# Reordering the transposes, copies and fillers inside the gated-recurrence loop of a fused three-layer transformer kernel

## The diff under test

The same operations are done in another order inside the loop; no arithmetic, buffer or transfer is added or removed. On TensorE the filler now comes straight after each level, ahead of the key transposes, the key-value products and the latent norms; the levels at which the transposes and products come are moved, and the mean square of head pair 0 moves into the last level. On ScalarE all of `latent_in` comes at the end of each level (before, at levels 11 to 13 it came ahead of the next exponentials), and the copies of the value rows (`rows_in("hi")`) come behind the root of the query norm. On VectorE `states`, `carried` and `sums` move to other levels, the last `states` from behind the loop to level 12.

```diff
@@ TensorE
             for n in range(STEPS):
                 now[0] = n
                 level(n)
-                if n in (2, 5, 10, 13):
-                    key_values((2, 5, 10, 13).index(n))
+                fill(FILL[n], 1 if n < 9 else 2)
+                if n in (0, 4, 8, 10):
+                    keys_turned((0, 4, 8, 10).index(n))
+                if n in (3, 5, 9, 11):
+                    key_values((3, 5, 9, 11).index(n))
                 if n == 2:
                     norm(f"q{l}", [gnt[:, 1, :], qtmp], 1)
                 if n == 4:
...
                 if n == UNIT_LEVELS:
                     recurrence_out(0)
-                fill(FILL[n], 1 if n < 9 else 2)
-                if n in (0, 3, 8, 11):
-                    keys_turned((0, 3, 8, 11).index(n))
+                if n == STEPS - 1:
+                    pe.wait_ge(*T.at("states", NH - 1, l))
+                    mean_square("h", 0, PT, gnt[:, 0, :])
 
             def recurrence_ends():
-                pe.wait_ge(*T.at("states", NH - 1, l))
-                mean_square("h", 0, PT, gnt[:, 0, :])
                 recurrence_out(1)
@@ ScalarE
                 if lv in (1, 2, 3):
                     level_copy(n - 1)
-                if n > STEPS - 4:
-                    latent_in(n - 1)
                 if n + 1 < STEPS:
                     exps(n + 1)
...
-                if n in (1, 4, 9, 12):
-                    keys_kept((1, 4, 9, 12).index(n))
+                if n in (1, 5, 9, 11):
+                    keys_kept((1, 5, 9, 11).index(n))
...
-                if done_at["hi", l] == n - 1:
-                    rows_in("hi", hi)
                 if n == 2:
                     root(OB[:, :], "ms", f"q{l}")
...
+                if done_at["hi", l] == n - 1:
+                    rows_in("hi", hi)
                 if done_at["rv", l] == n - 1:
                     rows_in("rv", rv)
-                if n <= STEPS - 4:
-                    latent_in(n - 1)
+                latent_in(n - 1)
@@ VectorE
-                if n in (3, 6, 11):
-                    states((3, 6, 11).index(n))
-                if n in (3, 8, 10):
-                    carried((3, 8, 10).index(n) + 1)
-                if n in (1, 2):
-                    sums(n + 1)
+                if n in (4, 6, 10, 12):
+                    states((4, 6, 10, 12).index(n))
+                if n in (2, 7, 10):
+                    carried((2, 7, 10).index(n) + 1)
+                if n in (2, 3):
+                    sums(n)
...
             masked(STEPS - 1)
-            states(NH - 1)
             rstd_first(PT[:, :], ("h", 0, l))
```

## The computation

```python
for l in range(DEPTH_2):                       # 2
    h = h + 0.5 * swiglu(rmsnorm_2(h, ffn1_norm[l]), ...)
    z = rmsnorm_2(h, mix_norm[l]) @ w_in[l]
    (c_q, c_kv, k_pe, z_u, z_v, hq, hf, hi, hg, rq, rk, rv, rg) = jnp.split(z, ...)
    y_a = mla_mixer(c_q, c_kv, k_pe, ...)      # latent attention
    y_b = spatial_gating_mixer(z_u, z_v, ...)
    y_c = hgrn2_mixer(hq, hf, hi, hg, lb_all[l], hg_norm[l])
    y_d = retention_mixer(rq, rk, rv, rg, ...)
    h = h + jnp.concatenate([y_a, y_b, y_c, y_d], axis=-1) @ w_out[l]
...
# hgrn2_mixer, per chunk of tokens, 4 heads of key width 128 and value width 64
    b = jnp.cumsum(gt, axis=2)                 # gt = log of the forget gate
    scores = einsum('bhtk,bhtsk,bhsk->bhts', qt, exp(b_t - b_s, causal), kt)
    o = scores @ vt + (qt * exp(b)) @ state
    state = exp(b_last) * state + (kt * exp(b_last - b))^T @ vt
```

## Baseline

| | |
|---|---|
| median of 3 runs | 3042.32 us (3041.55 to 3043.87) |
| the profiled execution | 3043.87 us, span 3042.5 us |
| TensorE busy (PE) | 3000.0 us, 99% |
| VectorE (DVE) | 1416.5 us, 47% |
| ScalarE (ACT) | 718.5 us, 24% |
| GpSimd (POOL) | 2203.5 us, 72% |
| TensorE in the chain that ended last | 86% |
| granted clock, whole span | 0.996 |

### One profiled run, no edit

One profiled execution on the slowest core, in us unless ns is written; L12 is line 12 of the kernel. 1 busy time (PEld: TensorE's weight loads), 2 busy tenths in 40 slices (PEclk: granted clock), 3 DMA queues, 4 the chain that ended last, 5 costly groups with the idle time before them and its releaser, 6 DMA issues.

```text
span 3042.5 us, 39262 instructions
## 1 busy us (share of the span) xinstructions
PE 3000.0 (99%) x14942; PEld 2431.7 (80%) x14942; DVE 1416.5 (47%) x2113; ACT 718.5 (24%) x1386; POOL 2203.5 (72%) x2524
## 2 busy tenths in 40 slices
PE   9999999999999999999999999999999999999998
PEld 7776777888888888877788888888888877888887
DVE  5467556777156421466732212622213677422214
ACT  3433222222021110344411101311002344111003
POOL 6665668988788777764487777877777554877775
PEclk9999999999999999999999999999999999999999
DMA  5222223333333332322133333333333221333332
GB/s 166 75 69 62 76 80 90 98 97 97 102 95 104 97 97 97 97 52 60 56 97 97 98 104 96 92 98 97 98 97 97 63 55 49 104 97 95 105 97 86
DMA packets 468149, 272.90 MB, mean 90 GB/s; under 512 B 21065, under 2 KB 463057, under 8 KB 467961
## 3 DMA queue, kind: packets, MB, share of 16 engines
q1 hardware_dynamic: 466632, 267.75, 29.9%
q10 hardware_dynamic: 1328, 2.64, 0.3%
HBM read 268.21 MB, written 2.12 MB: 89 GB/s over the span
## 4 chain that ended last, share of the span: by engine, by line
PE 86%; DVE 3%; ACT 2%; issue 0%; DVEq 0%; ACTq 0%
PE bank L715 17%; PE bank L716 17%; PE bank L724 17%; PE bank L1251 7%; PE bank L1243 7%; PE bank L1244 7%; PE bank L845 1%; PE bank L837 1%; PE bank L838 1%; PE bank L762 1%; PE bank L763 1%; DVE arena L2384 1%; PE bank L767 1%; PE bank L1096 1%; PE bank L863 1%; PE bank L864 1%
## 5 line engine op out<-in xcount | busy, mean ns | idle before, releaser
L672 POOL TENSOR_TENSOR wl<-raw,wh 128x256 fp32r<-128x256 f32 x2016 | 1640.8, 845 | 268.8 <-PE bank L724 178.2
L665 POOL TENSOR_SCALAR wh<-raw 128x1024 fp32r<-128x1024 f32 x504 | 566.5, 1124 | 549.8 <-PE bank L716 165.1
L715 PE MATMUL bank<-xh,wh 128*128 128x512 f32 x1552 | 611.2, 394 | 0.0
L716 PE MATMUL bank<-xl,wh 128*128 128x512 f32 x1552 | 604.5, 390 | 0.0
L2384 DVE TENSOR_TENSOR arena<-bank,nrm 128x512 f32<-128x512 f32 (+1 forms) x237 | 152.5, 683 | 542.2 <-PE bank L724 540.7
L724 PE MATMUL bank<-xh,wl 128*128 128x512 f32 x1552 | 390.6, 391 | 0.0
L2384 DVE TENSOR_TENSOR arena<-arena 128x512 f32<-128x512 f32 (+2 forms) x324 | 330.9, 1027 | 76.9 <-ACT arena L2128 12.7
L715 PEld LDWEIGHTS bank<-xh,wh 128*128 128x128 f32 x1552 | 292.0, 188 | 62.8 <-issue 2.1
L724 PEld LDWEIGHTS bank<-xh,wl 128*128 128x128 f32 x1552 | 289.9, 188 | 64.6 <-issue 4.6
L716 PEld LDWEIGHTS bank<-xl,wh 128*128 128x128 f32 x1552 | 291.8, 188 | 60.4 <-issue 1.2
L715 PE MATMUL bank<-arena_rounded,wh 128*128 128x512 f32 x816 | 319.0, 391 | 1.0 <-DVE arena L2384 1.0
(11 more groups left out here) (377 smaller groups left out, 4101.7 us busy)
## 6 DMA issues: line engine op xcount, KB each, us to landing
raw<-in_ffn_w_gate SPq DMA_DIRECT2D x176, 256.0 KB, 3.1
raw<-in_ffn_w_up SPq DMA_DIRECT2D x176, 256.0 KB, 3.1
raw<-in_ffn_w_down SPq DMA_DIRECT2D x176, 256.0 KB, 2.9
raw<-in_w_in SPq DMA_DIRECT2D x158, 256.0 KB, 3.1
raw<-in_w_up SPq DMA_DIRECT2D x88, 256.0 KB, 3.1
raw<-in_w_gate SPq DMA_DIRECT2D x64, 256.0 KB, 3.0
raw<-in_w_out SPq DMA_DIRECT2D x48, 256.0 KB, 3.0
raw<-in_w_down SPq DMA_DIRECT2D x44, 256.0 KB, 2.9
```

The lines of the kernel that those rows point to most:

```text
L665: pool.tensor_scalar(wh[:, s, :], raw[:, s, :], 1.0, 0.0, ALU.mult, ALU.add).then_inc(split, 1)
L672: ins = pool.tensor_tensor(wl[:, s, c], raw[:, s, c], wh[:, s, c].bitcast(F32), ALU.subtract)
L715: pe.matmul(psum, cols(wh, i), xhi, start=(i == 0), stop=False)
L716: ins = pe.matmul(psum, cols(wh, i), xlo, start=False, stop=False)
```

## A guess before measuring

TensorE, busy 99% of the span, was taken to set the end, so only its idle time in the loop counts. 3.8 us a layer lost, 7.6 for two, gave 3050 us, range 3043 to 3055.

## Timing with the edit

The edit cost 1.0% of the run time.

| | before | after |
|---|---|---|
| median | 3041.55 us (3038.54 to 3043.87, 5 runs) | 3072.75 us (3072.25 to 3074.03, 5 runs) |
| ratio | | 1.0104 (95% interval 1.0089 to 1.0118) |
| span of the profiled execution | 3042.5 us | 3070.0 us |
| TensorE busy | 3000.0 us | 3000.6 us |
| granted clock, whole span | 0.996 | 0.990 |

The change makes the kernel 31 us slower, 1.0%. TensorE is busy for the same time, so nearly all of the 27.5 us by which the profiled span grew is idle time of TensorE: 42.5 us before, 69.4 us after (span less busy). The two profiled executions took 3043.87 and 3071.3 us, so the spans differ by less than the medians do.

The account below looks back on a forecast made before the run.

Parts of the forecast that it names:

- Nothing to win in the middle of the loop: Middle of the fourteen-level loop: TensorE has no gap to win there, so the change was counted as 0, within 1 us.
- The latent values start 5.0 us later, or up to 5.5: End of loop: copies behind level 12's exponentials start the values 5.0 us later; states(2) ahead of a mask adds up to 0.5.
- 3.8 us a layer in sum for the end of the loop: End of loop, net loss: 5.0 us and up to 0.5 more, less 1.2, 0.3 and 0.2 us coming back.
- the wait at level 12: End of loop: TensorE's 1.22 us wait for a mask at level 12 goes away, giving back 1.2 us a layer.
- up to 0.5 us: End of loop: DVE's states(2), 0.8 us, stands ahead of the mask that releases level 11, costing up to 0.5 us more.
- Levels 2 and 3 within 1 us of nothing: Early loop: level 2's 1.54 us wait for the value rows mostly moves to level 3; counted 0, within 1 us.
- The clock moves this by 1 to 2 us a layer either way: End of loop: the gap grows to 7 us, the granted clock behind it falls to 0.69; 1 to 2 us a layer either way.

## Afterwards

### Why the prediction missed: it read the end of the loop and took the middle for safe

The forecast was 3050 us, 8 us slower; measured were 3072.75 us, 31 us slower (1.04%). The direction was right, the size was not.

**Main cause.** Two moves at level 7, one on TensorE and one on VectorE, work on each other. TensorE now does the first output product of the recurrence behind the filler of that level, about 5.6 us, and VectorE now makes the third head's decayed queries at level 7, ahead of the query norm and of the scaled pair for level 8. VectorE's operation overwrites the queries that TensorE's product reads, so it must wait for it. VectorE stood still for 13.5 us, then worked off 7.7 us with TensorE waiting 7.9 us for level 8 in the first layer and 8.3 in the second. These two moves alone, put into the kernel before, made it 0.67% slower (ratio 1.0067, 1.0051 to 1.0084), which is about two thirds of the whole 1.04%. With these two undone and ScalarE's latent copies put back ahead of the exponentials as well, the ratio was 1.0004 (0.9995 to 1.0013): the three moves are the whole loss. Of the two, TensorE's costs much even without VectorE's: with the decayed queries back at level 8 and the copies back, but the output product still behind the filler, the kernel was 0.49% slower (1.0034 to 1.0064). Level 8 then no longer waited for VectorE, but VectorE still stood 4.68 us for the product, and TensorE waited later, 2.95 us at the latent keys against 1.27 before. VectorE's move without TensorE's was measured only together with the copies' move (1.0084).

**Nothing to win in the middle of the loop, counted as 0 within 1 us.** This is the step that failed: the middle cost 7.9 and 8.3 us of waiting at level 8 in the two layers. It looked at what TensorE could gain there and was right that there was none: in the kernel before, TensorE was busy in all 48 us from 1312 to 1360. But no gap on the bottleneck says nothing about how much delay the engines behind it can take. The prediction did not follow the moved VectorE operation to the semaphore that it waits for, nor note that the product that raises this semaphore had itself gone behind the filler. The wait was plain in the code: it names the output product of head pair 0 for heads 2 and 3.

**The latent values start 5.0 us later, or up to 5.5.** Right in mechanism and size. Their wait grew from 2.24 to 7.59 us, 5.35 us a layer, because the copies stand behind exponentials that need level 11. With the copies put back ahead of the exponentials the wait was 1.93 us.

**3.8 us a layer in sum for the end of the loop.** Too small where it meets the rest. Undoing the copies' move in the changed kernel gave back 0.37 points, 5.6 us a layer; undoing it where the decayed queries were already back at level 8 gave only 0.18 points, 2.7 us a layer. The forecast lies between the two: the cost of one delay depends on the others, probably because both end in the same queues. The forecast took off 1.2 us a layer for the wait at level 12; when the copies were put back ahead of the exponentials in the changed kernel, TensorE's waits for VectorE's masked copies, of which this is one, grew by only 0.65 us a layer. Level 12 no longer waits after the change, as forecast. The wait of 1.23 us at level 11 stayed, and the turned queries wait 1.25 us that they did not, since the states' operation now stands ahead of them on VectorE (forecast: up to 0.5 us).

**Levels 2 and 3 within 1 us of nothing.** Right. The waits around levels 2 and 3 were 1.54, 1.30 and 0.18 us before and 3.78 and 0.18 after, 0.94 us more. The run with the three moves undone keeps that longer wait and is still as fast as the kernel before. In the first layer the norm's sums took 1.98 us after and 3.45 before, when they ran behind an idle 1.54 us and the granted clock from 1300 to 1312 us was 0.79.

**The clock moves this by 1 to 2 us a layer either way.** It does not explain the miss. TensorE's busy time after the change was 3000.6 us against 3000.0 (one execution each, and that of the kernel before was the slowest of its five, so 2 or 3 us could hide here). The granted clock did fall, to 0.77 in the gap at level 8 and 0.71 in that at the latent values, but for a good part while TensorE had nothing to do:

```profile
1358.60:1366.40 7.80, 0.00 (x0) 0.00 (x0) 7.33 (x8) 3.23 (x8) 3.73 (x4) 0.77 0.40 100
1366.40:1374.00 7.60, 7.53 (x54) 6.43 (x55) 6.17 (x8) 4.91 (x11) 0.97 (x1) 0.79 0.02 3
```

With the two moves at level 7 alone, in the kernel before, it was otherwise: 6.6 us of the loss were busy time (3006.6 us).

**What the single reversals would have told.** With the decayed queries back at level 8 alone, or the copies back alone, the kernel took 3061 us each time (ratio 1.0067 for both), 11 us less than changed. With both back it was still 1.0049. The largest single step in that chain was the third: moving the output product ahead of the filler, with the other two already back, took 0.45 points (ratio 1.0049 to 1.0004). As the first and only thing put back it took 0.20 points (1.0084). What stays open is a fair split among the three; only all three together have a cost that does not depend on the order in which they are undone.

### What to carry to other kernels

When an operation is moved earlier on an engine, look up every semaphore that it waits for and where the instruction that raises it stands now, above all if that was moved too: what costs is all the independent work queued behind the wait. A bottleneck engine with no gap in a stretch does not make the stretch safe; ask how late its helpers may be before it starves, which here was a few microseconds (before, VectorE started on the operands of level 8 at 1353.51, 7 us ahead of the level). Undo moves in groups as well as one by one, and put the suspected pair alone into the old kernel.

### What was not expected of the hardware

The longer idle time did not go with the larger loss to the clock. The run with both the decayed queries and the latent copies put back had 20 us less idle time of TensorE than the changed kernel (49.0 against 69.4 us), but 4.8 us more busy time (3005.4 against 3000.6): more of its low clock came where TensorE had work. After the change a good part fell into the gaps themselves (0.77 over the one at level 8), though not all: from 1398.3 to 1406.0 us TensorE was busy throughout at 0.65. In the run with both put back the four matmuls that turn the queries (L1312) took 3.32 us, against 1.88 before, at a granted clock of 0.65 over 1376 to 1384 us, a mix of the 1.2 and 2.4 GHz levels, after a gap of 2.95 us.
